# A diffusion backbone layer on eight cores: load order, a running maximum in the gates, and the seams between its phases

## The chip, the cores and the metric

The kernel runs on the 8 cores of one Trainium2 chip. Each core has the engines TensorE (PE), VectorE (DVE), ScalarE (ACT), GpSimd (POOL) and SyncE (SP, which here only issues DMAs), and 16 DMA engines. The metric is the device time in microseconds of the slowest core, from launch to the last output written. The cores don't talk to each other: each computes 2,048 of the 16,384 tokens and repeats what it needs from its batch's other tokens.

## What is computed

One layer over latent tokens x (2 x 8192 x 1024), with a context of 256 tokens per batch element. All 16-chunk scans start from the state that the context leaves.

```python
mod_x = silu(c) @ w_ada + b_ada                    # 6 vectors: shift, scale, gate, twice
hx = x * (1 + sc1) + sh1
px = hx @ w_in                                     # u, v (gMLP), q, k, v, o (mLSTM), gates
ya = gmlp_mix(px[..., :512], px[..., 512:1024])    # gelu, norm, 128x128 mix per chunk
# mLSTM, per head and chunk of 128; li, lf: log input and forget gate; m: running maximum
b = cumsum(lf)
m_new = max(b_last + m, (b_last - b + li).max())
C = exp(b_last + m - m_new) * C + sum_s exp(b_last - b + li - m_new)[s] * k[s] v[s]^T
h = num / max(abs(den), exp(-m_t))                 # scanned in both directions and added
x = layer_norm(ALPHA * x + g1 * (head_norm(ya, h) @ w_out))
f = (silu(conv(gate)) * conv(val)) @ w_down        # [val, gate] = (x * (1 + sc2) + sh2) @ w_up
x = layer_norm(ALPHA * x + g2 * f)
```

## The kernel before

Five programs are written out by hand, one per engine (`pe_prog`, `dve_prog`, `act_prog`, `pool_prog`, `sp_prog`), and semaphores order them. The order of the work on an engine is the order of the code. The phases:

**Start.** SP loads c, b_ada, constants and then w_ada's first four blocks (`wa[0..3]`, 1024 x 512 float32, 2 MB each), then the context. GpSimd's first instructions issue eight DMAs for the K and V columns of w_in (cast to bfloat16 on the way) and five for `wgb`, the gate weights, whose rows are 8 floats long. TensorE multiplies silu(c) with each block in float32 and transposes the row (`ada_T`), VectorE writes `mod`. Then GpSimd modulates x into `hTs` (L1560), for one slot's groups after another.

**Slots.** A slot is a run of tokens whose mLSTM state a core needs before its own: two context slots of 256 tokens and three segments of 2,048. Fourteen groups (`GROUPS`, 512 tokens each, 256 for the context, n = 0 to 13) go through TensorE: for each head h the K projection (`k_mm`, L580) and one V tile (`v_mm`, L589). ScalarE applies the middle tap (`k_center`, L915), VectorE the other two (`k_taps`, L1204 to L1208), ScalarE silu (`k_silu`, L930), TensorE transposes K (`k_T`, L600), VectorE weights it with the gates (`k_weight`, L1220), TensorE forms the state (`state_mm`, L610), VectorE adds it (`state_add`), and at a slot's end `chain_switch` picks, by the core's flags, which state starts which direction. Gates are computed in blocks of one or four groups (8 blocks): the projections `slot_gates` on TensorE (edge columns L542, gates L547), bias on VectorE, softplus on ScalarE, `slot_totals`, cumulative sums with triangular ones (`slot_sums`, L566 to L570), `slot_exponent`, and exp on ScalarE (`slot_weights`, L909 and L910). TensorE's `slot_gates(b)` waits for `s_gw`, ScalarE's weights of block b - 1. The K matmul of head e waits for the taps of head e - 2 (two PSUM banks).

**Own tokens.** `own_gates`, `own_softplus`, `gate_sums`, `own_chunk_sums` and `own_exps` do the same for the core's 2,048 tokens. In the t loop (g = 0 to 3, four tiles each) come u, v, o and q, k projections (L642, L649) with gelu, the gMLP mix, taps, and a matrix-vector product of w_ada's other columns done on VectorE (`mod3_rows`); TensorE reduces these (`mod3_mm`).

**Recurrence and output stage.** `diag_rows` and `bcast_row` spread the vector g1 over the partitions (into `g1bc`), `v_weight` and GpSimd scale V, `kv_mm(j)` and `state_step(j)` run the 16 chunk states, `w_out_scale` multiplies w_out by g1. Then a pipeline over 16 tiles (p = 0 to 19): scores, numerator and denominator, head norm, `y_T`, `out_mm` (L791), `z_sum`, layer norm, `x1_T` (L802).

**FFN.** 84 units u of 2 x 8 matmuls (L833), four pairs of PSUM banks in turn, with taps on ScalarE and VectorE; then `down(i)` for 16 tiles (L851), g2, residual, layer norm on VectorE (L1471 to L1476) and its affine part on GpSimd (L1677, L1679), and a store per tile.

```python
            if b:
                pe.wait_ge(s_gw, b)            # slot_gates: the weights of block b - 1
```

## Time and profile before

| | us |
|---|---|
| median of 3 runs | 1269.57 |
| lowest and highest | 1267.39, 1276.85 |
| the profiled execution, its own time | 1268.42 |
| its span, slowest of the 8 cores (0) | 1266.5 |
| span of the fastest core (4) | 1258.1 |

| engine | busy us | share of the span |
|---|---|---|
| TensorE | 1053.2 | 83% |
| VectorE | 826.8 | 65% |
| GpSimd | 650.9 | 51% |
| ScalarE | 618.4 | 49% |

The mean granted TensorE clock is 0.926 of the full 2.4 GHz on core 0 and 0.925 to 0.931 on the others. Times below are from the start of core 0's span. In the chain of work that ended last TensorE has 58%, VectorE 14%, ScalarE 10%, time without a visible reason 10%, DMA 4%. A busy engine isn't the bound by itself: what counts in a stretch is who waits for whom. Line numbers are those of the kernel before.

### The profile page before, as it was taken

How to read it: one execution, taken by the hardware profiler on the slowest of the kernel's cores; microseconds unless marked ns; L12 is line 12 of the kernel's file. 1: busy time of each engine (PE TensorE's matmuls, PEld its weight loads, DVE VectorE, ACT ScalarE, POOL GpSimd, SP SyncE). 2: the span in 40 equal slices, each digit the busy share in tenths (PEclk: the TensorE clock that was granted, in tenths of full speed). 3: DMA queues.
4: the chain of work that ended last, by engine and by line, in shares of the span. 5: the costliest groups of instructions: out<-in, count | busy, mean ns of one | idle time of the engine just before them, and what ended most of it. 6: DMA issues, size and time to landing. Idle time of an engine off the chain costs nothing.

```text
span 1266.5 us, 21009 instructions; the slowest of 8 cores (1258.1 to 1266.5 us)
## 1 busy us (share of the span) xinstructions
PE 1053.2 (83%) x6470; PEld 532.9 (42%) x6470; DVE 826.8 (65%) x1882; ACT 618.4 (49%) x1181; POOL 650.9 (51%) x601
## 2 busy tenths in 40 slices
PE   1668999999988988963347777699999999999995
PEld 0134455464543443432234454344444444444442
DVE  2024565656588778786758886377777777845655
ACT  0036665545444444534658999666566566510000
POOL 3058438043037767573734776555555555435554
PEclk9888998989999999995558999799999999999998
DMA  9948965130015043252213774144464455232322
GB/s 189 235 141 251 215 206 200 68 104 31 2 34 180 30 158 104 80 163 103 67 64 105 182 204 149 67 58 51 52 72 52 51 64 62 47 120 100 134 100 84
DMA packets 110318, 138.63 MB, mean 109 GB/s; under 512 B 55296, under 2 KB 62720, under 8 KB 110208
## 3 DMA queue, kind: packets, MB, share of 16 engines
q1 hardware_dynamic: 52688, 113.56, 27.4%
q0 software_dynamic: 55504, 23.06, 15.7%
q10 hardware_dynamic: 2016, 0.67, 0.3%
q8 instruction: 54, 0.88, 0.3%
q14 instruction: 56, 0.46, 0.1%
HBM read 137.24 MB, written 23.07 MB: 127 GB/s over the span
## 4 chain that ended last, share of the span: by engine, by line
PE 58%; DVE 14%; ACT 10%; issue 10%; DMA 4%; POOL 2%; DVEq 0%; POOLq 0%; ACTq 0%; another core or an unknown queue 0%; SPq 0%
PE pball L833 23%; PE pball L851 11%; PE pball L580 6%; PE pball L589 5%; PE pball L642 4%; DMA s_arena<-w_ada 3%; ACT s_arena L1070 3%; PE pball L521 2%; DVE s_arena L1327 2%; DVE s_arena L1325 2%; ACT s_arena L1052 1%; ACT s_arena L1032 1%; PE pball L649 1%; POOL s_arena L1623 1%; DVE s_sty L1314 1%
## 5 line engine op out<-in xcount | busy, mean ns | idle before, releaser
L833 PE MATMUL pball<-s_arena 128*128 128x512 bf16 x1344 | 293.1, 382 | 2.0 <-ACT s_arena L1070 2.0
L833 PEld LDWEIGHTS pball<-s_arena 128*128 128x128 bf16 x1344 | 132.1, 98 | 162.8 <-issue 6.1
L1560 POOL TENSOR_SCALAR s_arena<-s_arena,s_mod 128x512 bf16<-128x512 f32 (+1 forms) x144 | 110.8, 788 | 162.0 <-PE pball L589 62.7
L851 PE MATMUL pball<-s_arena 128*128 128x512 bf16 x672 | 145.4, 379 | 0.9 <-DMA s_arena<-w_down 0.9
L1108 ACT ACTIVATE s_xt<-pball,s_fcb,s_fcw 128x512 f32<-128x512 f32 x112 | 87.1, 778 | 82.6 <-PE pball L833 82.6
L1670 POOL TENSOR_TENSOR s_arena<-s_xt 128x512 bf16<-128x512 f32 x56 | 71.2, 1272 | 98.9 <-ACT s_xt L1099 98.9
L1501 DVE SCALAR_TENSOR_TENSOR s_xt<-pball,s_fcw,s_xt 128x504 f32<-128x504 f32 x112 | 82.7, 739 | 57.7 <-ACT s_xt L1108 57.4
L642 PE MATMUL pball<-s_arena 128*128 128x512 bf16 x512 | 116.4, 379 | 3.5 <-ACT s_xt L952 3.0
L580 PE MATMUL pball<-s_arena 128*128 128x512 bf16 (+1 forms) x448 | 110.5, 395 | 1.2 <-DVE s_arena L1208 1.2
L589 PE MATMUL pball<-s_arena 128*128 128x512 bf16 x416 | 103.7, 394 | 0.0
L1204 DVE SCALAR_TENSOR_TENSOR s_arena<-pball,s_cwk,s_arena 128x511 f32<-128x511 f32 (+1 forms) x56 | 39.9, 712 | 93.8 <-ACT s_arena L915 93.0
L851 PEld LDWEIGHTS pball<-s_arena 128*128 128x128 bf16 x672 | 65.7, 98 | 80.2 <-issue 1.4
L791 PE MATMUL pball<-s_arena 128*128 128x512 bf16 x256 | 64.8, 401 | 22.1 <-ACT s_arena L1039 22.1
L649 PE MATMUL pball<-s_arena 128*128 128x512 bf16 x256 | 63.4, 394 | 22.1 <-DVE s_arena L1329 22.1
L1505 DVE SCALAR_TENSOR_TENSOR s_xt<-pball,s_fcw,s_xt 128x504 f32<-128x504 f32 x112 | 77.5, 733 | 0.0
L1677 POOL TENSOR_TENSOR s_arena<-s_arena 128x1024 f32<-128x1024 f32 x16 | 37.6, 2349 | 75.9 <-DVE s_arena L1476 75.9
L642 PEld LDWEIGHTS pball<-s_arena 128*128 128x128 bf16 x512 | 49.4, 99 | 59.8 <-issue 5.5
L1092 ACT ACTIVATE s_rstd<-s_mv 128x1 f32<-128x1 f32 x16 | 3.2, 203 | 127.7 <-DVE s_mv L1474 127.6
L589 PEld LDWEIGHTS pball<-s_arena 128*128 128x128 bf16 x416 | 42.5, 102 | 53.4 <-issue 8.8
L521 PE MATMUL pball<-s_arena,s_siluc 128*2 128x512 f32 x64 | 30.8, 638 | 38.9 <-DMA s_arena<-w_ada 38.9
L580 PEld LDWEIGHTS pball<-s_arena 128*128 128x128 bf16 x448 | 44.4, 104 | 44.5 <-issue 12.3
L1108 ACT ACTIVATE s_arena<-pball,s_fcb,s_fcw 128x512 f32<-128x512 f32 x56 | 43.5, 778 | 37.3 <-PE pball L833 37.3
(208 smaller groups left out, 2083.7 us busy)
## 6 DMA issues: line engine op xcount, KB each, us to landing
s_arena<-xoT SPq DMA_DIRECT2D x12, 2048.0 KB, 10.2
s_arena<-w_ada SPq DMA_DIRECT2D x64, 256.0 KB, 3.7
s_arena<-w_up POOLq DMA_DIRECT2D x42, 256.0 KB, 4.8
s_arena<-w_ada SPq DMA_DIRECT2D x4, 2048.0 KB, 40.1
s_arena<-xT SPq DMA_DIRECT2D x4, 2048.0 KB, 8.6
s_xt<-x SPq DMA_DIRECT2D x16, 512.0 KB, 4.5
x1s<-s_arena SPq DMA_DIRECT2D x16, 512.0 KB, 2.7
s_arena<-x1s SPq DMA_DIRECT2D x16, 512.0 KB, 3.7
```

What stands on the lines that cost most here:

```text
L580: mm = pe.matmul(PB[e % 2][:, 0:W], lhsT=w_in[:, k, KCOL + h * 128:KCOL + (h + 1) * 128], rhs=hTs[sl % 2][:, k, g * W:(g + 1) * W], start= ...
L589: mm = pe.matmul(PB[2 + q % 2], lhsT=hTs[sl % 2][:, k, c0:c0 + 128], rhs=w_in[:, k, VCOL:VCOL + 512], start=(k == 0), stop=(k == 7))
L642: mm = pe.matmul(PB[2 + q % 2], lhsT=hTs[1][:, k, i * 128:(i + 1) * 128], rhs=w_in[:, k, c0:c0 + 512], start=(k == 0), stop=(k == 7))
L649: mm = pe.matmul(PB[e % 2], lhsT=w_in[:, k, 1024 + hc * 128:1024 + (hc + 1) * 128], rhs=hTs[1][:, k, g * 512:(g + 1) * 512], start=(k == 0 ...
L791: mm = pe.matmul(PB[hlf], lhsT=yTq[c % 2][:, k, :], rhs=w_out[:, k, hlf * 512:(hlf + 1) * 512], start=(k == 0), stop=(k == 7))
L833: mm = pe.matmul(PB[2 * (u % 4) + w], lhsT=w_up[fc % NWU][:, w, k, :], rhs=h2T[:, k, g * 512:(g + 1) * 512], start=(k == 0), stop=(k == 7))
L851: mm = pe.matmul(PB[b + hlf], lhsT=gT[fc][:, i * 128:(i + 1) * 128], rhs=w_dn[fc][:, hlf * 512:(hlf + 1) * 512], start=(fc == 0), stop=(fc ...
L1108: act.activation(out=tcv[w][u % 3], in_=PB[2 * (u % 4) + w], func=AF.Identity, bias=fcb[:, ch:ch + 1], scale=fcw[:, ch, 1:2]).then_inc(s_t ...
L1501: dve.scalar_tensor_tensor(out=t[w][:, :, 1:64], in0=P[w][:, :, 0:63], scalar=fcw[:, ch, 0:1], in1=t[w][:, :, 1:64], op0=ALU.mult, op1=ALU ...
L1505: dve.scalar_tensor_tensor(out=t[w][:, :, 0:63], in0=P[w][:, :, 1:64], scalar=fcw[:, ch, 2:3], in1=t[w][:, :, 0:63], op0=ALU.mult, op1=ALU ...
L1560: ins = pool.tensor_scalar(out=hTs[sl % 2][:, k, g * W:(g + 1) * W], in0=xin[:, k, :], scalar1=mod[:, 8 + k, vec:vec + 1], scalar2=mod[:, ...
L1670: pool.tensor_tensor(out=gT[fc][:, g * 512:(g + 1) * 512], in0=tcv[0][u % 3], in1=tcv[1][u % 3], op=ALU.mult).then_inc(s_gT, 1)
```

## The change

1. **Load order.** `wg` comes from the host laid out by partition, so that one DMA loads it. GpSimd issues it first, then waits for w_ada's third block (`s_wa[2]`) and issues the eight K/V DMAs behind it. SP waits for those (`s_kvw`) ahead of the first group of x.
2. **Slots.** ScalarE's silu of head h is issued behind the centre tap of head h + 1, so K's transposes and weightings stand at h = 1 and 2 instead of 0 and 1, and `state_mm(n - 1)` at h = 3. ScalarE's softplus of the next block stands in the next group. The next block's gate projection waits for VectorE's exponent (`s_gg`) and no longer for ScalarE's weights; `g_li` gets a second buffer.
3. **Running maximum.** As in the reference, a maximum m is carried along and subtracted ahead of exp: per block VectorE reduces li, TensorE transposes (`max_T`), VectorE reduces across and writes a diagonal (`max_diag`), TensorE spreads it (`max_spread`), VectorE updates m (`slot_exponent`, `m_switch`). Softplus is now max(-x, 0) + ln(1 + exp(-|x|)).
4. **Own gates.** Their sums (`gate_sums`, `own_chunk_sums`) stand in the t loop's first tile, `own_exps` behind the gelu of tile 1; the initial states are scaled by exp of the shift (`own_initial`).
5. **Ends.** At the recurrence `v_weight`, `kv_mm(0)` and `state_step(0)` stand ahead of spreading g1. The last tile's `out_mm` writes banks 4 and 5, and FFN units 0 and 1 stand between the transposes of the last tiles, with the units' banks turned by one pair. The last tile of the down projection is finished in two halves of 512 columns; the second one's affine part runs on VectorE, and it is stored apart.

```diff
-        for k in range(8):                                   # pool_prog
-            pool.dma_start(out=w_in[:, k, KCOL:KCOL + 1024], ...).then_inc(s_kvw, 16)
-        for s_ in range(5):
-            pool.dma_start(out=wgb[:, s_, :, :], ...).then_inc(s_wg, 16)
+        pool.dma_start(out=wgb[:], in_=wg_d).then_inc(s_wg, 16)
...
+        pool.wait_ge(s_wa[2], 16)
         for k in range(8):
...
+        sp.wait_ge(s_kvw, 128)                               # sp_prog
         for n in range(2, NGO):
             load_group(n)
...
             if b:                                            # pe_prog, slot_gates
-                pe.wait_ge(s_gw, b)
+                pe.wait_ge(s_gg, b)
...
+        def max_T(b):
+            pe.wait_ge(s_gin, b + 1)
+            pe.transpose(PB[7][0:4, 256:384], m_part, ident).then_inc(s_mxT, 1)
+        def max_spread(b):
+            pe.wait_ge(s_mxd, b + 1)
+            pe.matmul(PB[7][:, 228:232], lhsT=ones[0:4, :], rhs=m_diag[0:4, 0:4], ...).then_inc(s_mxb, 1)
...
             for h in range(4):                               # pe_prog, groups
                 k_mm(n, h)
+                if n and h == 3:
+                    state_mm(n - 1)
                 if h < GT[n]:
                     v_mm(n, h)
+                if h == 0 and n in B_FIRST:
+                    max_T(BLOCK_OF[n])
                 if h == 1 and n in B_FIRST:
+                    max_spread(BLOCK_OF[n])
+                if h == 2 and n in B_FIRST:
                     slot_sums(BLOCK_OF[n])
-                if n and 2 * h < GT[n - 1]:
-                    k_T(n - 1, h)
+                if n and h in (1, 2) and 2 * h <= GT[n - 1]:
+                    k_T(n - 1, h - 1)
-                if n and h == 2:
-                    state_mm(n - 1)
-        gate_sums(0, NT, 8)
...
                 if g == 0 and t == 0:                        # t loop
                     k_T(NG - 1, 1)
+                    pe.wait_ge(s_gm[7], 1)
+                    pe.matmul(PB[7][:, 128:136], lhsT=ones[0:8, :], rhs=m_diag, ...).then_inc(s_gm[8], 1)
+                    gate_sums(0, NT, 8)
                     state_mm(NG - 1)
...
-        pe.wait_ge(s_m3, 8)
-        bcast_row(0, diag1, 6)
         pe.wait_ge(s_kto, NT)
         pe.wait_ge(s_vev, NSLT + 64)
         pe.wait_ge(s_kta, NK0 + 32)
         kv_mm(0)
+        pe.wait_ge(s_m3, 8)
+        bcast_row(0, diag1, 6)
...
+            if p >= NT + 1 and p < NT + 3:                   # output stage
+                up(p - NT - 1)
...
+        def up(u):
+            fc, g = u // 4, u % 4
...
+            if u == 0:
+                pe.wait_ge(s_h2T, 8)
+                pe.wait_ge(s_hr, NT)
+            elif u == 1:
+                pe.wait_ge(s_h2T, 16)
+                pe.wait_ge(s_zt, NT - 1)
+            elif u == 2:
+                pe.wait_ge(s_h2T, 2 * NT)
...
+            ins = act.activation(out=g_w[b % 2][:, 0:nt, :], in_=g_lis[b % 2][:, 0:nt, :], func=AF.Exp)
+            if b >= 2:
+                ins = act.activation(out=g_dec[b % 2], in_=m_dec, func=AF.Exp)
...
-                k_silu(n, h)                                 # act_prog
-                if h == 2 and n in B_FIRST:
+                if h:
+                    k_silu(n, h - 1)
+                elif n:
+                    k_silu(n - 1, 3)
+                if h == 0 and n in B_FIRST and n:
+                    slot_gates(BLOCK_OF[n])
+                if h == 3 and n in B_FIRST:
                     slot_weights(BLOCK_OF[n])
...
+            if sl >= 2 and g0 == 0:                          # dve_prog, slot_exponent
+                m_switch(sl - 2)
+            V.inc(dve.tensor_tensor(out=g_li[:, 0:nt, :], ..., op=ALU.subtract))
+            if b < 2:
+                V.inc(dve.tensor_copy(out=m, in_=PB[7][:, 228:232]))
+            else:
+                V.inc(dve.tensor_tensor(out=m_dec, in0=m, in1=PB[7][:, 224:228], op=ALU.subtract))
+                V.inc(dve.tensor_tensor(out=m, in0=m_dec, in1=PB[7][:, 228:232], op=ALU.max))
+                dve.tensor_tensor(out=m_dec, in0=m_dec, in1=m, op=ALU.subtract)
+            dve.tensor_tensor(out=g_li[:, 0:nt, :], ..., in1=m..., op=ALU.subtract).then_inc(s_gg, 1)
...
+        for hlf in range(2):                                 # dve_prog, last tile
+            dve.wait_ge(s_wd, NT + hlf)
+            V.inc(dve.tensor_tensor(out=zh[hlf], in0=PB[...], in1=g2bc[...], op=ALU.mult))
+            V.inc(dve.scalar_tensor_tensor(out=zh[hlf], in0=x1q[...], scalar=ALPHA, in1=zh[hlf], ...))
+            V.inc(dve.bn_stats(out=stats[:, hlf, :], in_=zh[hlf]))
```

How the change orders three places. First GpSimd's program from its start; `wa2_landed` is w_ada's third block. Before:

```order
L1532 DMA s_arena<-w_in 128x1024 x8
L1534 DMA s_wgb<-wg 128x8x8 x5
L1535 MEMSET s_arena 128x3612
L1536 MEMSET s_gsm 128x8
L1537 MEMSET s_initF 128x516
```

Now:

```order
L1713 DMA s_wgb<-wg 128x320
L1714 MEMSET s_arena 128x3612
L1715 MEMSET s_gsm 128x8
L1719 DMA s_arena<-w_in 128x1024 [waits wa2_landed]
L1719 DMA s_arena<-w_in 128x1024 x7
L1720 MEMSET s_ms 128x64
L1721 MEMSET s_initF 128x516
```

The w_in DMAs have moved behind a wait and wg is one DMA. Second TensorE in the first context slot, from its second V tile to the next block's edge projection. Before:

```order
L589 MATMUL pball<-s_arena 128x512 x8
L566 MATMUL pball<-s_gsm,s_cst 128x8 [waits gate_softplus]
L568 MATMUL pball<-s_gsm,s_cst 128x4
L570 MATMUL pball<-s_gsm,s_cst 128x4 [waits gate_totals]
L580 MATMUL pball<-s_arena 128x256 [waits k_taps_added]
L580 MATMUL pball<-s_arena 128x256 x7
L580 MATMUL pball<-s_arena 128x256 [waits k_taps_added]
L580 MATMUL pball<-s_arena 128x256 x7
L542 MATMUL pball<-s_hE,s_arena 128x8 [waits gate_weights]
```

Now:

```order
L617 MATMUL pball<-s_arena 128x512 x8
L598 MATMUL pball<-s_ms,s_cst 128x4 [waits gate_maxima_diagonal]
L608 MATMUL pball<-s_arena 128x256 [waits k_taps_added]
L608 MATMUL pball<-s_arena 128x256 x7
L586 MATMUL pball<-s_gsm,s_cst 128x8 [waits gate_totals]
L588 MATMUL pball<-s_gsm,s_cst 128x4
L589 MATMUL pball<-s_gsm,s_cst 128x4
L608 MATMUL pball<-s_arena 128x256 [waits k_taps_added]
L608 MATMUL pball<-s_arena 128x256 x7
L562 MATMUL pball<-s_hE,s_arena 128x8 [waits gate_exponent]
```

The sums stand one K matmul later, the spread of the maximum is new, and the edge projection waits for VectorE's exponent. Third TensorE where the output stage ends, from the last out matmul (L791 before, L831 now) on; L802 and L842 are `x1_T`, L833 and L864 the FFN's units. Before:

```order
L791 MATMUL pball<-s_arena 128x512 x8
L802 MATMUL pball<-s_cst,s_arena 128x128 [waits ln1_normed,h2T_written]
L802 MATMUL pball<-s_cst,s_arena 128x128 x3
L802 MATMUL pball<-s_cst,s_arena 128x128 [waits ln1_normed,h2T_written]
L802 MATMUL pball<-s_cst,s_arena 128x128 x3
L802 MATMUL pball<-s_cst,s_arena 128x128 [waits ln1_normed,h2T_written]
L802 MATMUL pball<-s_cst,s_arena 128x128 x3
L802 MATMUL pball<-s_cst,s_arena 128x128 [waits ln1_normed,h2T_written]
L802 MATMUL pball<-s_cst,s_arena 128x128 x3
L833 MATMUL pball<-s_arena 128x512 [waits h2T_written,z1_summed,w_up0_landed]
L833 MATMUL pball<-s_arena 128x512 x63
```

Now:

```order
L831 MATMUL pball<-s_arena 128x512 x8
L864 MATMUL pball<-s_arena 128x512 [waits w_up0_landed,h2T_written,h_both]
L864 MATMUL pball<-s_arena 128x512 x15
L842 MATMUL pball<-s_cst,s_arena 128x128 [waits ln1_normed,h2T_written]
L842 MATMUL pball<-s_cst,s_arena 128x128 x3
L842 MATMUL pball<-s_cst,s_arena 128x128 [waits ln1_normed,h2T_written]
L842 MATMUL pball<-s_cst,s_arena 128x128 x3
L864 MATMUL pball<-s_arena 128x512 [waits h2T_written,z1_summed]
L864 MATMUL pball<-s_arena 128x512 x15
L842 MATMUL pball<-s_cst,s_arena 128x128 [waits ln1_normed,h2T_written]
L842 MATMUL pball<-s_cst,s_arena 128x128 x3
```

Unit 0 stands ahead of tile 14's two transposes and unit 1 behind them, ahead of tile 15's.

## Rows read from the trace of the kernel before

**Rows 1.** Busy table by stages: stretch, length, engines with counts, clock, DMA share, GB/s.

```profile
0.00:75.70 75.70, 32.16 (x80) 6.75 (x81) 10.35 (x13) 3.85 (x6) 15.78 (x25) 0.95 0.92 208
...
109.20:348.50 239.30, 230.00 (x1923) 128.96 (x1924) 138.71 (x286) 130.65 (x197) 93.28 (x124) 0.94 0.45 126
348.50:567.00 218.50, 186.22 (x970) 89.44 (x967) 178.46 (x570) 100.77 (x155) 145.53 (x160) 0.98 0.34 106
...
810.00:1104.00 294.00, 293.08 (x1345) 132.12 (x1346) 225.05 (x333) 174.48 (x252) 150.93 (x141) 0.99 0.46 54
```

**Rows 2.** Timeline of TensorE at the start: start, length, what, idle before and releaser.

```profile
27.83 8.41 PE L521 MATMUL pball<-s_arena,s_siluc 128*2 128x512 f32 x16 [27.83 <-DMA s_arena<-w_ada]
...
63.35 7.03 PE L521 MATMUL pball<-s_arena,s_siluc 128*2 128x512 f32 x16
...
77.76 0.57 PE L547 MATMUL pball<-s_wgb,s_arena 128*128 128x8 bf16 x16 [1.05 <-POOL s_arena L1560]
```

**Rows 3.** Page, DMA issues: tensor, queue, count, KB each, median us to landing.

```profile
s_arena<-xoT SPq DMA_DIRECT2D x12, 2048.0 KB, 10.2
...
s_wgb<-wg POOLq DMA_DIRECT2D x5, 16.0 KB, 44.1
```

**Rows 4.** DMA queues in 12 to 25 us: packets, MB, share of the engines.

```profile
q0 software_dynamic: 704, 1.23, 59.8%
q1 hardware_dynamic: 711, 1.45, 37.4%
```

**Rows 5.** Busy table of two stretches; the last numbers are DMA share and GB/s.

```profile
5.00:25.00 20.00, 0.00 (x0) 0.00 (x0) 6.84 (x2) 1.18 (x2) 9.02 (x10) 1.00 1.02 211
85.00:90.00 5.00, 2.83 (x24) 2.12 (x22) 2.50 (x7) 1.97 (x5) 1.53 (x3) 1.00 1.02 387
```

**Rows 6.** Waits of TensorE in 75 to 350 us: us in total, times, longest.

```profile
PE pball L542 <- ACT s_gsm L910: 7.5, 2, 4.0
PE pball L600 <- ACT s_xt L930: 7.1, 4, 2.8
...
PE pball L570 <- DVE s_gsm L1192: 1.9, 2, 1.4
```

**Rows 7.** Timeline rows of small float32 matmuls, cold matmuls and VectorE's operations.

```profile
85.53 0.36 PE L570 MATMUL pball<-s_gsm,s_cst 128*128 128x4 f32 x2
...
137.34 3.15 PE L580 MATMUL pball<-s_arena 128*128 128x512 bf16 x8
140.33 1.89 PE L589 MATMUL pball<-s_arena 128*128 128x512 bf16 x8
...
131.03 1.10 DVE L1163 SCALAR_TENSOR_TENSOR s_arena<-s_tmpS,s_flags,s_arena 128x516 f32<-128x516 f32 x1
...
242.54 0.75 DVE L1204 SCALAR_TENSOR_TENSOR s_arena<-pball,s_cwk,s_arena 128x511 f32<-128x511 f32 x1 [0.66 <-ACT s_arena L915]
...
244.43 1.29 DVE L1220 TENSOR_TENSOR s_arena<-pball,s_gsm 128x512 bf16<-128x512 bf16 x2
...
580.68 0.16 DVE L1400 TENSOR_SCALAR s_mod<-s_mod 128x8 f32<-128x8 f32 x1
```

**Rows 8.** Timeline of VectorE: the last slot's state is added.

```profile
357.78 0.94 DVE L1236 SCALAR_TENSOR_TENSOR s_arena<-s_arena,pball 128x129 f32<-128x129 f32 x4 [1.05 <-PE pball L610]
```

**Rows 9.** Waits of TensorE in 345 to 575 us, the longest in total.

```profile
PE pball L649 <- DVE s_arena L1329: 22.1, 14, 4.1
```

**Rows 10.** Timeline of TensorE: kv_mm(1), and the first FFN units.

```profile
582.50 0.59 PE L732 MATMUL pball<-s_arena 128*128 128x129 bf16 x4 [3.57 <-DVE s_arena L1373]
...
809.95 12.28 PE L833 MATMUL pball<-s_arena 128*128 128x512 bf16 x43 [1.96 <-ACT s_arena L1070]
```

**Rows 11.** Timeline: the residual add of the first and last tile, GpSimd's last operation.

```profile
1117.64 1.23 DVE L1524 SCALAR_TENSOR_TENSOR s_arena<-s_arena 128x1024 f32<-128x1024 f32 x1
...
1252.50 2.75 DVE L1524 SCALAR_TENSOR_TENSOR s_arena<-s_arena 128x1024 f32<-128x1024 f32 x1
...
1261.08 2.34 POOL L1679 TENSOR_TENSOR s_arena<-s_arena 128x1024 f32<-128x1024 f32 x1
```

## The prediction: what bounds the kernel now, and what the change does to it

> **What bounds the kernel now.** I read the busy table by stages first [rows 1]. The reader is to see four regimes. Until 75.7 us TensorE is busy 32 of 76 us and the DMA engines are full: the kernel loads. From 109 to 348 us (projections of the other segments) TensorE is busy 230 of 239 us and bounds. From 348.5 to 567 it is busy 186 of 218 us, VectorE 178: they take turns. From 810 to 1104 (and in the down projection behind it) TensorE has next to no idle time, so a change can only start that part earlier. Then the timeline of the start [rows 2]: the four blocks of w_ada matmuls wait for their DMA, the last ends at 70.4, and the first gate projection against hT starts at 77.76, 7.4 us later (add bias, write mod, modulate one context slot on GpSimd). Then the waits of TensorE [rows 6], and the places where phases meet.
>
> **The start: +20.0 us.** Before, w_in's K and V columns (8 DMAs of 512 KB read) and five scattered wg DMAs are issued at 1.5 us and share the engines with w_ada; a wg DMA took 44 us to land [rows 3]. In 12:25 the software queue (w_in) held 59.8% of the engines and SP's queue (w_ada) 37.4%, 1.45 MB in 13 us or 112 GB/s [rows 4]. Afterwards w_ada runs alone (with the small constants) until its third block has landed. A DMA queue alone reached 387 GB/s in 85:90, and a mixed stretch 211 GB/s in 5:25 [rows 5]; I take 330, nearer to the first, as nothing large stands beside it. Three blocks are 6.3 MB: 4 + 19 = 23 us. The fourth then shares with w_in as before, at 112 GB/s: 2.1 MB take 19 us, so it lands at 42. Its matmuls take 8.4 us (cold, as the first block), then come the 7.4 us: 42 + 8.4 + 7.4 = 57.8, against 77.76. That is 20.0 us. The other things which that gate waits for: w_in K/V (4.2 MB) and the context (2.1 MB) beside block four, 8.4 MB read from 23 us on at some 300 GB/s (112 plus 187 read for w_in, from the same two rows), all landed by 51. SP now holds the x groups back until K/V has landed; the next one is needed only when slot 0's K matmuls are over, 10 us after the first, so it has 17 us for a transfer of 10 [rows 3], hidden. Bounds: if block four isn't slowed, K/V and context (51) bind: 27; if w_ada keeps the mixed 211 GB/s, block four lands at 44, but K/V, issued at 34, at 62 or later: 10.
>
> **Projections of the segments: +5.3 and +3.6.** TensorE waited 7.5 us (2 times, 4.0 at most) at the edge projection for ScalarE's weights, and 7.1 us (4 times) at the transposes of K for the last silu [rows 6]. The first wait now ends with VectorE's exponent, before a table load and exp; the second goes since the transposes and the silu stand a head later. In the two context slots 7.5 us of waits fall to some 2 (VectorE's chain still follows the second last K matmul directly): +5.3. In the later groups the 7.1 us and some 2.3 at half clock behind the pauses (eight matmuls in 3.15 us against 1.89 a little later) go, and 1.9 us of waits for the gate totals [rows 6, 7]: +11.3 in all. Against it: per block a transpose and a spread of the maximum on TensorE. The nearest row is the float32 pair of 128x4, which held it 0.23 us (85.53 to 85.76) [rows 7]; two of those for six blocks, 2.7 us. State matmuls now stand behind the second weighting of K: taps end 3.0 us after the K matmul's end at 241.4 and one pair of weightings, begun at 244.43, takes 1.3 [rows 7], so they are ready at 4.3, while TensorE comes after V, transposes and the next K at 3.9: 0.5 us in each of five groups without gate sums, 2.5. In group 3 the copies and the chain switch (operations of up to 1.10 us [rows 7], 4.7 together) stand ahead of the maximum that TensorE waits for: 2.5. Net 11.3 - 2.7 - 2.5 - 2.5 = +3.6. VectorE gets some 10 small instructions per block, 85 in all; one takes 0.16 us and some 0.1 to the next where that depends on it [rows 7], 22 us in all, and in 109 to 348 VectorE is busy 139 of 239 us. It is hidden as long as it stands in VectorE's waits for taps; if the cover is gone each block costs its 2 us.
>
> **Own gates and sums: -0.5 and -3.0.** The own gates' chain gets longer (switch, reduce, softplus split), but K's last silu with its table load still ends last before the transposes: -0.5. The own chunk sums leave the place ahead of K's weightings for one behind them, 2.1 us with the shift, of which 1.05 us lay idle (before 357.78 [rows 8]). Eight scalings, each like one of the four operations in that row (0.94 us), replace two wide copies of 0.43: some +1.4 us with the waits, and ScalarE puts its exps and two table loads between gelus. From there to 398 us VectorE has no pause, and TensorE waits for its taps (22.1 us, 14 times [rows 9]); so nearly all counts: 3.0. Bounds 1 and 6.
>
> **Ends reordered: +4.5 and +6.4.** At the recurrence TensorE waited for the diagonal, spread the row and only then did kv_mm(0); kv_mm(1) started at 582.50 [rows 10]. Now v_weight and kv_mm(0) go at 572, the row is spread behind them (3.8 us more), ScalarE copies it by 578, and kv_mm(1) starts there: +4.5. From there the chain repeats as before, so nothing is given back. At the FFN's entry TensorE transposed tiles 14 and 15 only, with a wait before each half, and the first up unit started at 809.95 [rows 10]. Two units (16 matmuls each, 3.45 us) now stand in those gaps; what they push back is tile 14's transpose by 2 us, half of it regained: the third unit starts at 810.4 instead of 809.95. 6.9 - 0.5 = +6.4.
>
> **Last tile halved: +3.5.** Half of multiply, add and stats runs under the second half's matmuls, and GpSimd's last two operations (the last 2.34 us on 1024 columns, the one before the same [rows 11]) become 512 wide beside VectorE: 4.4 us if both halves run at full speed. The add took 2.75 us beside GpSimd and 1.23 without it [rows 11]: two-input VectorE operations stretch there, which takes some 2 us back. I take 3.5, bounds 2.5 and 4.4. The Trainium skill's page "SBUF — State Buffer" says in its part on the doors of SBUF that VectorE and GpSimd hold a shared port pair as an exclusive lock for a whole instruction, where the VectorE one reads two SBUF tensors. The trace agrees with it as far as 2.75 against 1.23 us go. By that rule the two affine halves can't overlap, and this term would be 2.5.
>
> **Sum.** 20.0 + 5.3 + 3.6 - 0.5 - 3.0 + 4.5 + 6.4 + 3.5 = 39.8 us. The profiled execution took 1268.42 us (span 1266.5), so 1228.6; it lies 1.15 us below the median of the three, 1269.57. For a median: 1229 to 1230; I say 1229.
>
> **The rivals.**
> - The load stays slow (15%). The first 75 us may be bound by memory and not by what shares the queues: 211 GB/s with every engine full speaks for it, 387 in 85:90 against [rows 5]. The start gives 10 instead of 20: 1239.
> - The longer gate chain costs TensorE in the segments (12%): 2 us in each of six blocks, 12 us, and the term of +3.6 turns into -8: 1241. For it speaks that VectorE has to serve taps of two K matmuls at most behind; against it, that it is idle 42% of that stretch [rows 1].
> - More is freed (15%): block four isn't slowed, 27 at the start, and the recurrence and t loop lose nothing: 1219.
> - Slower (3%): the gate exponent, for which the next gates' projection now waits, loses its cover (K, state and V matmuls, 4.4 us). If sums, taps and exponent (7.7 us) were all exposed in 8 blocks, that is 62 us, 1291. It decides from 6.6 us per block on (39.8 + 12.7 us over 8).
> - The change doesn't do what it says (2%): wg's DMAs were no load and w_ada was bound by the float32 matmuls. Four blocks of 7.0 to 8.4 us are 31 us, far from 70, which speaks against it [rows 2]; then the rest alone gives 20: 1249.
>
> **How the numbers follow.** The forecast has 53%. 1% is 12.7 us, about what a measurement can tell from no change; below a gain of 12.7 lie only parts of the last two rivals and mixtures of the first two: within 1% 4%, slower 3%, faster 93%. The range reaches from 1212 (27 at the start, the t loop unharmed, no stall in group 3) to 1247 (10 at the start and half the chain's price): it leaves out some 2 in 10.
>
> **What would show it.** The w_ada blocks' matmuls end near 50 us and the gates' first projection starts at 58; at the edge projections of the second and third slot TensorE waits 1 us each, at the transposes of K not at all, at the state matmuls 0.5 us; VectorE's first statistics of the t loop come 1 us and its taps 3 us later against the stage's start; kv_mm(1) starts 8 us after the last own K transpose instead of 12; two up units stand between the last out matmuls and the third; from the last matmul to the end 12 us instead of 15.5. I'm wrong if the first gate projection starts after 68, or if TensorE is idle for over 15 us in the segments.

## The result: a gain of some 1.3% where 3% was forecast

The changed kernel takes 0.9852 of the time before (95% interval 0.9805 to 0.9899). With 1270.7 us for before, that is 1252 us, 19 us less. The forecast was 1229, with a range up to 1247, so the sign was right and the size was not. A second measurement gave 0.9882 (0.9863 to 0.9901), 15 us less. (Runs in which some cores ran at a lower clock, two of the first four, are left out of these ratios; with them the plain median is 1286.5 us.) The profiled run took 1257.2 us.

First the spans of the cores in that run, since the slowest one sets the time (three of the eight are shown):

```profile
core 0: 1252.2 us, clock 0.926
core 3: 1255.5 us, clock 0.925
core 5: 1245.8 us, clock 0.935
```

Before, the spans were 1258.1 to 1266.5 us, and core 0 was the slowest. The forecast was read from that one alone. Now core 3 is the slowest, so below I compare core 0 with core 0, and then the means over all eight. This is the busy table of core 0 after (stretch, length, engines with their counts, TensorE's granted clock, DMA share, GB/s), cut at the same events as [rows 1]:

```profile
0.00:65.50 65.50, 33.74 (x112) 7.84 (x113) 3.43 (x13) 3.85 (x6) 13.39 (x26) 0.90 0.93 240
65.50:95.90 30.40, 26.04 (x240) 17.43 (x241) 15.80 (x53) 18.61 (x31) 20.95 (x31) 0.78 0.56 189
95.90:342.50 246.60, 231.20 (x1896) 128.78 (x1894) 157.53 (x363) 126.07 (x193) 89.64 (x124) 0.95 0.45 124
342.50:355.90 13.40, 9.27 (x58) 5.53 (x56) 5.61 (x18) 6.81 (x9) 0.00 (x0) 0.75 0.01 2
355.90:565.30 209.40, 184.46 (x915) 86.47 (x913) 171.79 (x562) 96.87 (x150) 144.26 (x159) 0.95 0.35 106
565.30:640.10 74.80, 25.33 (x174) 19.05 (x173) 55.96 (x160) 43.70 (x137) 45.66 (x33) 0.54 0.31 101
794.70:1092.50 297.80, 292.56 (x1362) 133.25 (x1360) 226.41 (x338) 182.31 (x275) 160.97 (x145) 1.00 0.45 56
```

The rows to read are the first, the third and the fourth. A clock of 1.00 is the full 2.4 GHz, and 0.50 is 1.2 GHz (half clock). The start ends at 65.5 us and not at 57.8. The projections of the segments are longer than before (246.6 us against 239.3 from the same point). The own block, 13.4 us, was 9.4:

```profile
348.50:357.90 9.40, 5.67 (x51) 3.23 (x49) 4.98 (x12) 6.00 (x9) 0.00 (x0) 1.00 0.00 0
357.90:562.80 204.90, 179.38 (x914) 85.16 (x912) 169.71 (x553) 93.03 (x143) 143.92 (x159) 0.98 0.34 109
```

(These are two stretches of the kernel before: its own block, and the rest of its t loop.)

The next table has the mean over the eight cores of each profiled run, in us. A stage runs from one first or last matmul to the next: the first gate projection against hT, the first projection of the t loop, the last state matmul of the segments, the last projection of the t loop, the first numerator, the last out matmul, the last up matmul, the last down matmul, the end.

| run | first gate projection at | segments | own block | rest of t loop | recurrence | outputs | up | down | tail | span |
|---|---|---|---|---|---|---|---|---|---|---|
| before | 74.7 | 269.6 | 9.3 | 205.1 | 78.7 | 154.6 | 306.0 | 147.3 | 16.0 | 1261.3 |
| changed | 66.2 | 274.5 | 12.6 | 208.5 | 74.7 | 154.5 | 297.6 | 147.1 | 13.0 | 1248.6 |
| changed, again | 66.4 | 273.5 | 12.8 | 208.6 | 74.7 | 154.5 | 297.9 | 147.2 | 13.1 | 1248.6 |
| new start alone | 67.0 | 270.6 | 9.3 | 206.4 | 78.3 | 154.7 | 305.5 | 147.3 | 15.9 | 1255.0 |
| K and V issued early | 70.8 | 270.9 | 9.3 | 205.6 | 78.4 | 154.8 | 305.8 | 147.1 | 16.0 | 1258.6 |
| start and ends | 67.6 | 269.3 | 9.3 | 205.3 | 74.8 | 154.6 | 299.0 | 147.0 | 12.9 | 1239.8 |
| the same, context split | 63.0 | 271.5 | 9.3 | 205.8 | 74.8 | 154.3 | 299.7 | 147.1 | 12.8 | 1238.3 |
| order without maximum | 67.6 | 271.4 | 13.1 | 206.7 | 74.8 | 154.9 | 299.4 | 147.1 | 12.3 | 1247.0 |
| own silu first | 67.6 | 271.4 | 8.4 | 209.3 | 74.7 | 154.5 | 298.4 | 147.2 | 13.1 | 1244.5 |
| and state matmuls later | 66.0 | 268.2 | 8.9 | 208.1 | 74.3 | 153.8 | 299.3 | 147.1 | 13.1 | 1238.8 |
| order fixed | 67.2 | 265.9 | 9.1 | 207.4 | 74.4 | 154.3 | 298.0 | 147.4 | 12.4 | 1236.1 |
| order fixed, split | 63.6 | 266.6 | 9.3 | 207.3 | 74.5 | 154.2 | 298.3 | 147.3 | 12.4 | 1233.5 |
| changed, fixed, split | 64.5 | 268.0 | 8.7 | 208.7 | 74.5 | 153.9 | 298.6 | 147.1 | 13.0 | 1237.0 |

Between the first two rows the start gives 8.5 us, the recurrence 4.0, the up stage 8.4 and the tail 3.0; the segments take 4.9, the own block 3.3 and the rest of the t loop 3.4. With 0.3 us in the outputs and the down projection that is 12.7 us.

**The start.** TensorE's matmuls of w_ada, the edge projection and the first gate projection (timeline of core 0, after):

```profile
15.37 15.61 PE L541 MATMUL pball<-s_arena,s_siluc 128*2 128x512 f32 x32 [15.37 <-DMA s_arena<-w_ada]
33.32 7.03 PE L541 MATMUL pball<-s_arena,s_siluc 128*2 128x512 f32 x16 [1.99 <-DMA s_arena<-w_ada]
42.41 8.72 PE L541 MATMUL pball<-s_arena,s_siluc 128*2 128x512 f32 x16 [1.73 <-DMA s_arena<-w_ada]
58.66 0.99 PE L562 MATMUL pball<-s_hE,s_arena 128*128 128x8 bf16 x32 [6.17 <-DMA s_arena<-w_in]
61.05 8.64 POOL L1744 TENSOR_SCALAR s_arena<-s_arena,s_mod 128x256 bf16<-128x256 f32 x16 [22.56 <-DMA s_arena<-ctxrT]
65.52 0.57 PE L567 MATMUL pball<-s_wgb,s_arena 128*128 128x8 bf16 x16 [5.87 <-POOL s_arena L1744]
```

Block four had landed by 42.4 us, as forecast, but that is luck: the third landed at 33.3 and not at 23, and the fourth then took 9 us and not 19. K, V and the context, forecast to be done at 51, now end last, at 58.7 and 61.0. The busy table of the same stretch shows why: from 5 us on the DMA share stays at 0.94 to 1.03 whatever is on the queues, and none of these stretches moves 330 GB/s.

```profile
5.00:12.00 7.00, 0.00 (x0) 0.00 (x0) 0.53 (x2) 1.25 (x2) 0.43 (x2) 1.00 0.96 273
12.00:20.00 8.00, 4.63 (x7) 0.80 (x8) 0.00 (x0) 0.00 (x0) 0.00 (x0) 1.00 0.94 292
20.00:25.00 5.00, 5.00 (x13) 1.01 (x12) 0.00 (x0) 0.59 (x1) 0.00 (x0) 1.00 0.97 217
25.00:33.00 8.00, 6.32 (x18) 1.34 (x16) 0.17 (x1) 0.59 (x1) 0.00 (x0) 1.00 0.99 298
42.00:58.00 16.00, 9.44 (x24) 2.12 (x24) 2.57 (x9) 0.59 (x1) 0.00 (x0) 0.84 1.03 198
```

The start's edit has a second part beside the order, the layout of wg. These are the rows of GpSimd's queue in the first 60 us of core 0 (packets, MB, share of the engines), in the kernel before and in the run with the new start alone:

```profile
q0 software_dynamic: 6065, 2.18, 35.9%
q0 software_dynamic: 1296, 2.18, 23.5%
```

The same 2.18 MB take 12.4% of 60 us less, 7.4 us of all 16 engines: 4,839 of the 6,065 packets were pieces of wg of 16 bytes. The second context slot, the last thing that the first gates need, landed at 67.8 us on the mean of the cores before, and at 61.6 after. No run has the layout without the order, so how much of the start's gain is due to each is shown only in part, by K and V issued early, below.

**The segments.** What TensorE waited for in 65.5:342.5 (us in total, times, longest):

```profile
PE pball L598 <- DVE s_ms L1226: 5.6, 3, 2.8
PE pball L638 <- DVE s_arena L1361: 5.1, 7, 0.9
PE pball L586 <- DVE s_gsm L1312: 3.0, 2, 2.3
PE pball L628 <- DVE s_arena L1361: 3.0, 2, 1.6
PE pball L562 <- DVE s_gsm L1338: 1.9, 1, 1.9
PE pball L567 <- DVE s_gsm L1338: 1.0, 1, 1.0
```

The waits of [rows 6] for ScalarE are gone, all 14.6 us of them (7.5 at the edges, 7.1 at the transposes of K). In their place stand 19.6 us of waits for VectorE, where there were 3.4: at the maximum's spread (L598), at the state matmuls (L638), at the totals (L586), and at the transposes of K for the bank that VectorE's weighting still reads (L628). On the mean of the cores TensorE's idle time in this stage is 19.7 us before and 20.1 after. The stage grew by busy time, from 249.9 to 254.4 us: the maximum's matmuls take 3.4 of it.

**The own block.** ScalarE's and TensorE's rows around the t loop's first matmuls:

```profile
343.83 1.28 ACT L939 ACT_TABLE_LOAD   x1
345.12 0.31 ACT L939 ACTIVATE s_arena<-s_arena 128x128 f32<-128x128 f32 x1
345.52 0.31 ACT L941 ACTIVATE s_arena<-s_arena 128x128 f32<-128x128 f32 x1
345.85 1.28 ACT L991 ACT_TABLE_LOAD   x1
347.15 0.63 ACT L991 ACTIVATE s_xt<-s_arena 128x512 bf16<-128x512 f32 x1
348.02 1.01 PE L628 MATMUL pball<-s_cstb,s_xt 128*128 128x128 bf16 x8 [3.65 <-ACT s_xt L991]
348.83 3.62 PE L676 MATMUL pball<-s_arena 128*128 128x512 bf16 x8
```

The own softplus (L939, L941) and two table loads stand between the last two silus. The last taps were added at 343.36, so from there the last silu waits for ScalarE's own order alone. In the kernel before, the softplus stood ahead of the last centre tap and was done at 347.47; behind the last taps (350.12) came one table load and the silu. TensorE pauses 3.65 us, and behind that pause eight matmuls take 3.62 us, half clock. The same place in the kernel before:

```profile
352.38 0.61 PE L600 MATMUL pball<-s_cstb,s_xt 128*128 128x128 bf16 x8 [2.02 <-ACT s_xt L930]
352.82 1.89 PE L642 MATMUL pball<-s_arena 128*128 128x512 bf16 x8
```

**The ends.** The up units that were moved ahead, and the first ones behind them:

```profile
794.93 3.62 PE L864 MATMUL pball<-s_arena 128*128 128x512 bf16 x16
801.20 3.62 PE L864 MATMUL pball<-s_arena 128*128 128x512 bf16 x16
809.38 5.99 PE L864 MATMUL pball<-s_arena 128*128 128x512 bf16 x27 [1.75 <-ACT s_arena L1138]
```

The last tile's affine halves, on GpSimd and VectorE side by side:

```profile
1245.95 1.43 POOL L1863 TENSOR_TENSOR s_arena<-s_arena 128x512 f32<-128x512 f32 x1 [3.04 <-DVE s_arena L1703]
1246.37 1.56 DVE L1706 TENSOR_TENSOR s_arena<-s_arena 128x512 f32<-128x512 f32 x1
1247.53 1.52 POOL L1865 TENSOR_TENSOR s_arena<-s_arena 128x512 f32<-128x512 f32 x1
1248.04 1.56 DVE L1708 TENSOR_TENSOR s_arena<-s_arena 128x512 f32<-128x512 f32 x1
```

### The profile page after: what moved, and what is told of

The parts are those of the page before. It is cut to its first block, busy times and chain, and to the rows that moved or that the text cites. A ratio compares the mean times of both kernels' runs of the same rounds, so it can differ in the third digit from the quotient of the medians.

```text
span 1255.5 us, 21337 instructions; the slowest of 8 cores (1245.5 to 1255.5 us)
## 1 busy us (share of the span) xinstructions
PE 1063.1 (85%) x6497; PEld 538.7 (43%) x6497; DVE 848.8 (68%) x1992; ACT 617.2 (49%) x1181; POOL 640.5 (51%) x598
## 4 chain that ended last, share of the span: by engine, by line
PE 57%; DVE 14%; ACT 11%; issue 9%; DMA 3%; SPq 2%; POOL 2%; DVEq 0%; ACTq 0%; POOLq 0%
PE pball L864 23%; PE pball L906 11%; PE pball L676 5%; PE pball L608 5%; PE pball L617 4%; ACT s_arena L1138 3%; DMA s_arena<-ctxrT 3%; PE pball L683 2%; DVE s_arena L1482 1%; DVE s_arena L1480 1%; ACT s_arena L1120 1%; SPq L396 1%; ACT s_arena L1100 1%; PE pball L831 1%; PE pball L638 1%
## 5 line engine op out<-in xcount | busy, mean ns | idle before, releaser
L864 PE MATMUL pball<-s_arena 128*128 128x512 bf16 x1344 | 290.6, 379 | 1.7 <-ACT s_arena L1138 1.7
L864 PEld LDWEIGHTS pball<-s_arena 128*128 128x128 bf16 x1344 | 131.4, 98 | 160.1 <-issue 2.0
L1744 POOL TENSOR_SCALAR s_arena<-s_arena,s_mod 128x512 bf16<-128x512 f32 (+1 forms) x144 | 105.8, 748 | 135.7 <-PE pball L617 69.7
L831 PE MATMUL pball<-s_arena 128*128 128x512 bf16 x256 | 64.9, 401 | 22.1 <-ACT s_arena L1107 22.1
L676 PEld LDWEIGHTS pball<-s_arena 128*128 128x128 bf16 x512 | 50.7, 101 | 64.5 <-issue 13.0
L976 ACT ACTIVATE s_arena<-pball,s_qkb,s_cwk 128x512 f32<-128x512 f32 (+1 forms) x56 | 41.6, 742 | 72.3 <-PE pball L608 71.9
L1863 POOL TENSOR_TENSOR s_arena<-s_arena 128x1024 f32<-128x1024 f32 (+1 forms) x16 | 36.6, 2290 | 73.8 <-DVE s_arena L1636 70.7
```

The source lines that it names most:

```text
L676: mm = pe.matmul(PB[2 + q % 2], lhsT=hTs[1][:, k, i * 128:(i + 1) * 128], rhs=w_in[:, k, c0:c0 + 512], start=(k == 0), stop=(k == 7))
L831: mm = pe.matmul(PB[hlf if c < NT - 1 else 4 + hlf], lhsT=yTq[c % 2][:, k, :], rhs=w_out[:, k, hlf * 512:(hlf + 1) * 512], start=(k == 0), ...
L864: mm = pe.matmul(PB[2 * ((u + 3) % 4) + w], lhsT=w_up[fc % NWU][:, w, k, :], rhs=h2T[:, k, g * 512:(g + 1) * 512], start=(k == 0), stop=(k ...
L1744: ins = pool.tensor_scalar(out=hTs[sl % 2][:, k, g * W:(g + 1) * W], in0=xin[:, k, :], scalar1=mod[:, 8 + k, vec:vec + 1], scalar2=mod[:, ...
```

## The experiments

### The new start alone

```diff
 # the kernel before; pool_prog
+pool.dma_start(out=wgb[:], in_=wg_d).then_inc(s_wg, 16)
+pool.wait_ge(s_wa[2], 16)
 for k in range(8):  # K and V columns of w_in
 # sp_prog
+sp.wait_ge(s_kvw, 128)
 for n in range(2, NGO):
```

> The kernel before with the new start alone: wg in one contiguous transfer, w_ada first, w_in's K and V columns issued once its third block has landed, the x groups behind K and V. Theory A (the DMA engines are full until everything that the first gate projection needs has landed, so the order changes only what is last): that projection starts near 65.5 us as in the changed kernel, the 12.2 us gained there pass through unchanged to the end, and the kernel is 11 to 13 us faster than before. Theory B (the gain at the start was as large as the 20 us forecast and another part of the change delays it, or the later stages lose because the start is earlier): the projection starts near 58 us, or the stage from it to the t loop gets longer than before's 270.7 us by more than 2 us.

Measured: 0.9916 of before (0.9899 to 0.9933), 10.7 us less. The first gate projection starts at 67.0 us on the mean of the cores, 7.7 earlier, and the segments behind it take 270.6 against 269.6. Theory A holds in kind: the projection is far from theory B's 58 us, and the stage behind it didn't grow by 2 us. Its 11 to 13 us came from core 0 and were too much. The mean span is 6.3 us shorter; the other 1.4 of the 7.7 lie in the segments and the t loop, no more than these move from run to run.

### K and V issued early

```diff
 # the same; pool_prog
-pool.wait_ge(s_wa[2], 16)
+pool.wait_ge(s_wa[0], 16)
```

> The kernel with the new start alone, but w_in's K and V columns issued once the first block of w_ada has landed (near 15 us) and not the third (33 us). Theory A (all sixteen DMA engines are full from 5 to 58 us whatever the order, so what counts is the sum of what must land before the first gate projection): the last w_ada block lands some 8 to 12 us later than at 42 us, K and V earlier, and the first gate projection starts within 2 us of the 67 us of the run with the new start alone. Theory B (the forecast's: each queue has a rate of its own, and K and V are late only because they are issued late): it starts 8 us or more earlier, near 58 us.

Measured: 0.9957 (0.9938 to 0.9976), so half of the start's gain is lost. Nothing waits for w_in or the context any more, but the last of w_ada's matmuls starts at 62.9 us on the mean instead of 50.4, and the vector mod and the modulation follow only then (core 3):

```profile
57.00 7.03 PE L522 MATMUL pball<-s_arena,s_siluc 128*2 128x512 f32 x16
65.02 0.38 PE L514 MATMUL pball<-s_cst,s_m3b 2*128 2x2 f32 x4 [0.65 <-ACT s_m3b L875]
69.34 1.00 PE L543 MATMUL pball<-s_hE,s_arena 128*128 128x8 bf16 x32 [3.95 <-DVE s_hE L1175]
71.38 0.57 PE L548 MATMUL pball<-s_wgb,s_arena 128*128 128x8 bf16 x16 [1.04 <-POOL s_arena L1562]
```

The matmuls moved by 12.5 us, where theory A gave 8 to 12, and the projection by 3.8, against its 2. Theory B, which wanted it earlier, falls. Here the second context slot landed at 61.6 us on the mean, and with the new start alone at 62.4: the two orders deliver the same sum in nearly the same time, and what the order decides is which chain follows the late transfers. Behind w_ada it is the longest (14.4 us on core 3, from 57.00 to 71.38). So 3.8 us of the start's gain hang on when K and V are issued; the 3.9 us that are left against the kernel before came with the new layout of wg and with K and V no longer ahead of w_ada's first block, and these two weren't separated.

### Start and ends, with the gates as before

```diff
 # the kernel before, with the start above, and from the change only:
+kv_mm(0)
+pe.wait_ge(s_m3, 8)
+bcast_row(0, diag1, 6)
...
+            if p >= NT + 1 and p < NT + 3:
+                up(p - NT - 1)
...
+        for hlf in range(2):
+            dve.wait_ge(s_wd, NT + hlf)   # last tile by halves
```

> The kernel before with the new start and the reordered ends (recurrence, two up units ahead, last tile halved), but with the gates' code of before: no running maximum, the weights for the next gates' projection from ScalarE, the silus where they were, own's sums where they were. Theory A (the gates' part costs what is missing): the stages read from the changed kernel add up to 12.2 for the start, 4.0 for the recurrence, 8.6 for the up units, 1.0 for the down projection's start and 3.0 for the last tile, 28.8 us in all, so 1240 us and 12 to 15 us faster than the changed kernel. Theory B (the ends gave what was forecast, and the loss lies in a lower clock of the whole program): 1250 us or more, no faster than the changed kernel.

Measured: 0.9793 (0.9772 to 0.9813), 26 us less than before and 7 to 11 us less than the changed kernel with its gates' part. It came out at 1246 us, not at the 1240 of theory A, which took the start's gain from core 0 alone (3.7 us too much) and the up units' 8.6, where this run has 7.0. The stages say the same as the time: segments 269.3, own block 9.3, rest of the t loop 205.3, all as before, and the mean span is 8.8 us shorter than the changed kernel's. So the gates' part of the change is a loss.

### The order without the maximum

```diff
 # the changed kernel; pe_prog
-                if h == 0 and n in B_FIRST:
-                    max_T(BLOCK_OF[n])
-                if h == 1 and n in B_FIRST:
-                    max_spread(BLOCK_OF[n])
 # slot_exponent on VectorE: li minus the sums, no maximum; m_dec is the copied total
 # own_initial: two copies instead of eight scalings
```

> The changed kernel without its running maximum: no transposes and spreads of maxima on TensorE, no maxima on VectorE, the decay from the totals, the own initial states copied and not scaled. The order of silus, weightings, sums and waits stays that of the change. Theory A (the maximum's small operations are what VectorE and TensorE wait for): the waits at the spread (5.6 us) go, those at the state matmuls shrink below 3 us, and the kernel is 7 to 12 us faster than the changed one. Theory B (the new order of the silus, weightings and state matmuls costs by itself): less than 4 us faster; the waits at the state matmuls and at the transposes of K for VectorE's weightings (5.1 and 3.0 us in the stage) remain.

Measured: 0.9836 (0.9811 to 0.9862). Against the two measurements of the changed kernel that is 2 to 6 us; the interval overlaps that of the first and ends where that of the second begins. The segments fall from 274 to 271.4, no shorter than the 269.6 of before. The waits at the state matmuls (6.7 us, 9 times, on core 0) and at the transposes (3.0) are all there, and the spread's wait has gone to the totals (L586):

```profile
PE pball L638 <- DVE s_arena L1324: 6.7, 9, 0.9
PE pball L586 <- DVE s_gsm L1291: 6.1, 6, 2.7
PE pball L628 <- DVE s_arena L1324: 3.0, 2, 1.6
```

Theory A's 7 to 12 us are refuted. Theory B's waits are all there, and its bound of 4 us lies inside the 2 to 6. So the maximum costs some us, and without it the new order still gives nothing: its waits for VectorE take what the old ones for ScalarE took.

### Own silu first

```diff
 # the changed kernel; act_prog
-                if h == 3 and n == NG - 1:
-                    own_softplus()
         k_silu(NG - 1, 3)
+        own_softplus()
 # dve_prog
-        own_softplus()
         state_add(NG - 2)
         k_weight(NG - 1, 0)
         k_weight(NG - 1, 1)
+        own_softplus()
```

> The changed kernel with the own gates' softplus (exp, ln and their two table loads on ScalarE) behind the last silu of K instead of ahead of it, and VectorE's addition behind K's weightings. Theory A (in the changed kernel the own block's transposes of K wait 3.6 us for that silu, and the clock granted to TensorE falls to half behind the pause: 16 matmuls of 0.43 instead of 0.22 us): the wait falls below 1 us, no matmul of the t loop's first 12 us runs at half clock, and the kernel is 3 to 7 us faster than the changed one. Theory B (the time is lost later anyway, in VectorE's chain of the t loop or at the gelus that now wait behind the softplus): within 2 us of the changed kernel.

Measured: 0.9833 (0.9812 to 0.9853), 2 to 6 us better than the changed kernel's two values. The own block falls from 12.6 to 8.4 us on the mean. On core 0 the wait falls from 3.65 to 0.20, and both sets of eight matmuls run at full clock (a wait of 1.50 us for VectorE at the own sums is new):

```profile
339.38 0.61 PE L628 MATMUL pball<-s_cstb,s_xt 128*128 128x128 bf16 x8 [0.20 <-ACT s_xt L991]
339.82 1.89 PE L676 MATMUL pball<-s_arena 128*128 128x512 bf16 x8
```

Theory A holds. The rest of the t loop did not get shorter (209.3 against 208.5). The segments' 271.4 us aren't due to this edit, as the next run shows.

### The changed kernel again

> The changed kernel as it is, once more, beside the others. All theories: 0.985 of before; the stage of the segments between 271 and 275 us on the mean of the cores, which shows how far that stage moves from one run to the next, since the run with the own softplus moved has the same code there and took 271.4 against 274.5 us.

Measured: 0.9882 (0.9863 to 0.9901). Its segments took 273.5 us, and 274.5 in the first profile, while own silu first, with the same code there, took 271.4. The stage thus moves by 2 to 3 us from run to run, and this spread goes with TensorE's granted clock: 0.94, 0.95 and 0.96 in the stage, at 274.5, 273.5 and 271.4 us. Sorted by the order of the work, the profiles have 269.3 to 271.5 us (five with the old order), 271.4 to 274.5 (these three), and with the state matmuls later, as below, 268.0 and 268.2 with the maximum, 265.9 and 266.6 without it. A difference inside a group isn't read.

### State matmuls behind the fourth V projection

```diff
 # own silu first; pe_prog
+                if h < GT[n]:
+                    v_mm(n, h)
                 if n and h == 3:
                     state_mm(n - 1)
-                if h < GT[n]:
-                    v_mm(n, h)
```

> The changed kernel with the own softplus behind the last silu, and the state matmuls of a group issued behind the fourth V projection instead of ahead of it. Theory A (the state matmuls wait 0.9 us each, 7 to 9 times, because VectorE weights K only after the taps of the third K projection): the waits at the state matmuls (5.1 to 6.2 us) fall below 1 us, the stage of the segments is 4 to 6 us shorter, and the kernel 3 to 6 us faster than with the own softplus moved alone (0.9833 of before). Theory B (VectorE paces the stage in these groups and the wait appears at the next K projection or transpose instead): less than 2 us.

Measured: 0.9828 (0.9798 to 0.9859), 7 us better than the changed kernel in the same comparison (0.9882). Against own silu first (0.9833, another comparison) the times can't tell it apart. The stages can: on the mean of the cores TensorE's idle time in the segments falls from 20.7 to 13.6 us, and the stage from 271.4 to 268.2. The waits for VectorE at the state matmuls are gone from core 0's list. Theory A holds for the waits. The stage got 3.2 us, less than its 4 to 6: beside the 7.1 us of idle time that went, busy time rose by 4.0, at a granted clock of 0.93 against the 0.96 of own silu first. Against the mean of the three profiles with the changed order, 273.1, it is 4.9 us.

### The context split

```diff
 # start and ends; sp_prog and pool_prog
-...then_inc(s_xc, 16)
+...then_inc(s_xcb if n else s_xc, 16)
-pool.wait_ge(s_xc, 32)
+pool.wait_ge(s_xcb if n else s_xc, 16)
```

> New start and reordered ends with the old gates' code, and the first modulation on GpSimd waits for the first context slot only, not for both. Theory A (the first gate projection is held by the last bytes of the second context slot, which landed at 61.0 us, and by the 4.4 us of the modulation behind it, while K and V landed at 58.6 us): the projection starts 3 to 5 us earlier, at 63 to 65 us, and the kernel is 3 to 5 us faster than the run without the split, 0.976 of before. Theory B (both context slots land together, as they share the engines): no change within 1 us.

Measured: 0.9805 (0.9786 to 0.9824), no better than the 0.9793 without it. The first gate projection does start 4.6 us earlier (63.0 against 67.6), but 2.2 us are gone by the end of the segments (at a granted clock of 0.93 there, against 0.94, and no more than that stage moves from run to run), and another 0.5 and 0.7 in the t loop and the up stage. In the fixed order, below, the split gained 3.6 us at the start, 2.6 in the mean span, and 3.6 in the comparison. Whether its gain reaches the end is inconclusive at this size. TensorE's waits behind the first gates, up to 112 us, were nearly the same with and without it (7.5 us at the edges in both, on core 0), so no wait was found that gives the gain back.

### The fixed orders

Three kernels join the repairs: the order without the maximum with own silu first and later state matmuls; the same with the context split; and the whole change, maximum included, with all three repairs.

> The changed kernel without the running maximum, with the own softplus behind the last silu and the state matmuls behind the fourth V projection. Theory A (the new order of the silus is worth what was forecast for it, once its own waits for VectorE are taken out): the stage of the segments takes 264 to 267 us on the mean of the cores against 269.6 before and 271.4 in the order without maximum; with own block 9 and t loop 206 the kernel comes to 0.975 to 0.978 of before, faster than start and ends alone (0.979). Theory B (VectorE's work at the block heads holds the stage): segments above 268 us, 0.979 or more.

> The same with the first modulation waiting for the first context slot only. Theory A (the 4.6 us which the split gains at the start pass through): 3 to 5 us faster than the same kernel without the split. Theory B (what the split gains is given back in the segments, as in the first kernel with it, where the stage grew from 269.3 to 271.5 us and the time stayed): within 2 us.

> The whole change, running maximum included, with the three repairs: own softplus behind the last silu, state matmuls behind the fourth V projection, context split. Theory A (these three waits are most of what the change lost): start 63 us, segments 268, own 9, t loop 208, so 1236 us and 0.976 to 0.979 of before, against 0.985 to 0.988 of the changed kernel. Theory B (the maximum itself costs most of it): above 0.981.

Measured: 0.9779 (0.9758 to 0.9800), 0.9751 (0.9731 to 0.9771) and 0.9778 (0.9755 to 0.9801). All three are in the main as their theories A said. The second, 1240 us, is the fastest of all, 13 to 17 us under the changed kernel. The third computes all that the change computes, at 1243 us. The fixed order has segments of 265.9 and 266.6 us, some 4 shorter than the five profiles with the old order (270.4 on their mean). So the later silus are worth something once their own waits are repaired, though not the forecast's 8.9. In time alone the first can't be told from start and ends (0.9793). Between the last two the maximum costs 0.0027 of the time, 3.4 us, with intervals that overlap, and 3.5 us of the mean span; of that 1.4 are in the segments and 1.4 in the t loop.

## Why the forecast was wrong, step by step

- **The start, forecast +20.0, measured 8.5 on the mean (12.2 on core 0).** The failing step is "I take 330, nearer to the first, as nothing large stands beside it", with "Three blocks are 6.3 MB". From 5 to 33 us the stretches moved 217 to 298 GB/s, 275 over all, and by 33 us it wasn't 6.3 MB that had landed but 8.0: SP's queue had moved 7.2, with constants and the head of block four, and ScalarE's queue 0.7. So the third block came at 33.3 us instead of 23, and the issue of K and V with it. What was costed behind it, "all landed by 51", took 27.7 us (33.3 to 61.0) where 28 were given, and was late by those 10 us alone. w_ada's matmuls did end at 51.1 us, near the forecast's 50, by the luck named above, but they no longer decided. The context did, with 4.5 us of modulation behind it: 65.5 us. That 330 was too much could be seen in a row of the kernel before. With engines as full (share 1.02) as in the 387 GB/s of [rows 5], it moved 206:

```profile
5.00:12.00 7.00, 0.00 (x0) 0.00 (x0) 4.54 (x2) 1.18 (x2) 7.00 (x8) 1.00 1.02 206
```

  A full share says nothing of the rate. The bound given as the low end (10) and the first rival, "The load stays slow" (15%), were nearer. The last rival's "wg's DMAs were no load" is refuted by the 7.4 us of engine time above. The second fault was to read one core. Core 0 started its gates at 77.8 us, the mean of the eight at 74.7.
- **The segments, forecast +5.3 and +3.6, measured 2.3 in the two context slots and -7.2 behind them.** The waits for ScalarE went as forecast. What failed is the term of the state matmuls, "0.5 us in each of five groups": they waited up to 0.9 us, seven times (nine without the maximum). The 3.0 us at the transposes of K had no term at all, and the maximum's spread and the totals waited 8.6 us where 2.5 stood. So TensorE's idle time in the stage, forecast to fall by some 10 us, is what it was (19.7 us on the mean before, 20.1 after). The rest of the miss is busy time. The 2.3 us "at half clock behind the pauses" did not come back (the K and V matmuls took 194.3 us before and 195.0 after), and the maximum's matmuls took 3.4 us, not 2.7. The sign "TensorE is idle for over 15 us in the segments" had been named as what would prove me wrong. The rival "The longer gate chain costs TensorE in the segments" (12%), with 1241 us, named the right engine, but the gate chain is only part of it: the waits at the state matmuls and the transposes stay without the maximum.
- **The own gates, forecast -0.5, measured -3.3.** The silu does end last, as the step "K's last silu with its table load still ends last" says. What it missed is that the softplus, with a table load of its own, now stands behind the last centre tap and so between the taps and that silu. The pause grew by 1.6 us, and half clock behind it cost most of the rest: eight matmuls 3.62 instead of 1.89 us. Own silu first took all of it back.
- **The own sums, forecast -3.0, measured -3.4.** The size is right by luck, since the path named did not carry it. VectorE's first taps do come 6 us later against the stage's start (31.3 us behind it, and 25.3 before), twice the forecast's 3, but TensorE's idle time in the rest of the loop did not grow (25.6 us on the mean before, 25.3 after). Its busy time did, and the granted clock there is 0.96 instead of 0.98. It did so too where the pause at the own block was repaired, so that pause isn't the cause. The profiles without the maximum have 206.7 to 207.4 us here, those with it 208.1 to 209.3, and those with the old order 205.1 to 206.4, so about half of the loss goes with the maximum; which step lowers the clock stays open.
- **The recurrence, forecast +4.5, measured 4.0.** The size is right, one step of the way isn't. "ScalarE copies it by 578, and kv_mm(1) starts there" came 2 us later than that, counted from the transposes of K. On core 0 kv_mm(1) starts 10.1 us behind the last own transposes of K, 12.05 before, not the 8 forecast, since the row is spread only at 577.8, when VectorE has finished the first state step and added mod. That is 2.0 us gained. Another 1.6 come at the next step, since the second half of kv_mm(1) no longer waits for GpSimd: kv_mm(2) starts 14.4 us behind the transposes, and 18.0 before.
- **The up units, forecast +6.4, measured 8.4.** The hoisting works as described, and there is a gain which the sum left out. Before, TensorE came out of its pauses at half clock, and the first 15 up matmuls, from 809.95 us [rows 10], took 6.23 us. Now 27 take 5.99, so 15 take 3.3: 2.9 us. Against that the third unit starts 14.7 us behind the last out matmul's group (809.38 - 794.7), and the first did 13.6 behind it before (809.95 - 796.4): 1.1 us later, not 0.5. 6.9 - 1.1 + 2.9 = 8.7, where core 0 shows 8.6 and the mean 8.4. The other runs with this edit show 6.3 to 8.1 on the mean, so the forecast's 6.4 isn't far off.
- **The last tile, forecast +3.5, measured 3.0.** The two halves overlap in the rows, but hardly in work. Four operations of 512 columns took 3.65 us from 1245.95 to 1249.60. Two of GpSimd's at half of its 2.34 us and two of VectorE's at half of the 1.22 us that its two-input operation on 1024 columns took elsewhere (789.41) add up to 3.56: an estimate, but it is the time of taking turns. The rule of the Trainium skill's page "SBUF — State Buffer", section "SBUF: two separate sides", on the shared port pair, an exclusive lock for the whole instruction where VectorE reads two SBUF operands beside GpSimd, fits this better than an overlap at full speed. The 2.5 that it gave was as near as my 3.5.

In sum, the ends gave 15.4 us where 14.4 were forecast, the start 8.5 of 20.0, and the gates' part -11.6 instead of +5.4. The miss is the last two, 11.5 and 17.0 us.

## What to carry to other kernels

While all DMA engines are busy, time the load as bytes over the rate of that very stretch, and count all bytes that move in it, not only those waited for. In the two orders tried with the same layout the last context landed within 1 us, so order mainly chose which chain follows the late transfers; put the longest chain's data first. Count small packets apart: 16-byte ones took 7.4 us of all engines here. When a wait for one engine is removed by issuing later, list what the next engine has to finish before the new place: here 14.6 us of waits for ScalarE went, and those for VectorE rose from 3.4 to 19.6 us, and moving one group of matmuls behind a projection took 7 us of idle time away. Read a stage on all cores before it is priced: core 0 alone made the start 3.7 us larger than the mean (12.2 against 8.5).

## What the runs showed of the hardware

A pause can cost more than its length. TensorE kept full clock behind 2.02 us of waiting at the own block and was granted half clock behind 3.65 us at the same place: K's eight transposes took 1.01 us instead of 0.61, and eight 512-column matmuls 3.62 instead of 1.89. The reverse was seen at the up units, where matmuls fill the old pauses: the first 15 behind them took 3.3 us instead of 6.23. The mean granted clock of the segments was 0.92 to 0.96. Between profiles with the same order of work it goes with the stage's length (0.94, 0.95, 0.96 at 274.5, 273.5, 271.4 us), but it doesn't explain the differences between orders: the longest stage (274.5) had 0.94 and the shortest (265.9) 0.93.

A full share of the DMA engines went with very different rates: 206 GB/s at the start before, 217 to 298 in the new start, 198 (written) with the casting loads beside it, 387 in 85:90 [rows 5].
